# One subtraction of a weight-splitting step is moved from VectorE to GpSimd in the first FFN

**Profile.** How to read it: one execution, slowest core, us unless ns; L and a number is a source line. 1 busy time by engine, 2 the same in 40 slices (tenths; PEclk the granted TensorE clock), 3 DMA queues, 4 the chain that set the end, 5 groups by cost and what they waited for, 6 DMA issues and landing times.

```text
span 1153.0 us, 17892 instructions
## 1 busy us (share of the span) xinstructions
PE 1024.3 (89%) x7682; PEld 967.7 (84%) x7682; DVE 796.4 (69%) x989; ACT 482.3 (42%) x571; POOL 165.2 (14%) x83
## 2 busy tenths in 40 slices
PE   4679478897797989996999899999999899999987
PEld 2368378897797989996988768999998899999987
DVE  4547966775589999786795836664467676666654
ACT  4433310243353435343774325533254454444452
POOL 0279952300113630000000000000000000000000
PEclk8989678998888999999999959999999899999999
DMA  8755442522344666555456626372445355555530
GB/s 288 252 191 190 146 146 73 172 86 73 121 138 153 212 197 207 185 158 133 89 140 156 123 51 143 112 137 87 91 129 183 110 183 183 183 183 183 183 111 37
DMA packets 143759, 170.58 MB, mean 148 GB/s; under 512 B 2784, under 2 KB 133104, under 8 KB 143680
## 3 DMA queue, kind: packets, MB, share of 16 engines
q1 hardware_dynamic: 142032, 165.63, 48.3%
q10 hardware_dynamic: 1200, 2.43, 0.6%
q0 software_dynamic: 448, 1.38, 0.4%
HBM read 168.37 MB, written 1.05 MB: 147 GB/s over the span
## 4 chain that ended last, share of the span: by engine, by line
PE 53%; DVE 13%; ACT 3%; issue 2%; DMA 2%; DVEq 0%; ACTq 0%
PE bank L1013 15%; PE bank L1015 15%; PE bank L1014 15%; DVE wlo L552 4%; PE bank L1426 3%; DVE arena L1874 3%; ACT whi L543 2%; DMA raw<-in_w_in_dram 1%; PE bank L1370 1%; PE bank L1369 1%; DVE arena L1993 1%; DVE arena L1605 1%; DVE arena L1954 1%; PE bank L1047 1%; PE bank L1307 1%
## 5 line engine op out<-in xcount | busy, mean ns | idle before, releaser
L1013 PE MATMUL bank<-hhi,whi 128*128 128x256 f32 (+1 forms) x2000 | 588.7, 294 | 63.5 <-ACT hhi L593 13.9
L1014 PE MATMUL bank<-hlo,whi 128*128 128x256 f32 (+1 forms) x2000 | 580.5, 290 | 0.0
L1015 PE MATMUL bank<-hhi,wlo 128*128 128x256 f32 (+1 forms) x2000 | 580.2, 290 | 0.0
L1013 PEld LDWEIGHTS bank<-hhi,whi 128*128 128x128 f32 x2000 | 391.4, 196 | 74.0 <-issue 66.4
L552 DVE TENSOR_TENSOR wlo<-raw,whi 128x2048 fp32r<-128x2048 f32 x131 | 312.4, 2386 | 156.3 <-ACT whi L543 134.9
L1014 PEld LDWEIGHTS bank<-hlo,whi 128*128 128x128 f32 x2000 | 391.9, 196 | 3.6 <-issue 1.0
L1015 PEld LDWEIGHTS bank<-hhi,wlo 128*128 128x128 f32 x2000 | 391.2, 196 | 2.7
L543 ACT ACTIVATE whi<-raw 128x2048 fp32r<-128x2048 f32 x131 | 250.3, 1912 | 208.1 <-PE bank L1015 136.1
L1874 DVE SCALAR_TENSOR_TENSOR arena<-arena,params 128x256 f32<-128x256 f32 x176 | 83.1, 543 | 13.8 <-ACT arena L743 13.8
L507 POOL TENSOR_TENSOR raw<-raw,small 128x2048 f32<-128x2048 f32 x16 | 64.3, 4017 | 164.2 <-DMA raw<-in_w_ada_dram 164.2
L2240 DVE SCALAR_TENSOR_TENSOR arena<-bank,params,arena 128x255 f32<-128x255 f32 (+1 forms) x88 | 36.4, 476 | 34.2 <-ACT arena L946 34.0
(11 more groups left out here) (310 smaller groups left out, 988.8 us busy)
## 6 DMA issues: line engine op xcount, KB each, us to landing
raw<-in_w_in_dram SPq DMA_DIRECT2D x46, 1024.0 KB, 8.0
raw<-in_w_up_dram SPq DMA_DIRECT2D x44, 1024.0 KB, 5.1
raw<-in_w_ada_dram SPq DMA_DIRECT2D x24, 1024.0 KB, 5.5
raw<-in_w_down_dram SPq DMA_DIRECT2D x22, 1024.0 KB, 4.9
raw<-in_w_branch_dram SPq DMA_DIRECT2D x6, 1024.0 KB, 5.2
raw<-in_w_out_dram SPq DMA_DIRECT2D x4, 1024.0 KB, 5.7
raw<-in_w_o_dram SPq DMA_DIRECT2D x4, 1024.0 KB, 5.1
raw<-in_w_ple_gate_dram SPq DMA_DIRECT2D x4, 1024.0 KB, 5.2
```

Of the source, the lines that this page charges most:

```text
L1013: pe.matmul(o, wh, ah, start=start, stop=False, **kw)
L1014: pe.matmul(o, wh, al, start=False, stop=False, **kw)
L1015: return pe.matmul(o, wl, ah, start=False, stop=stop, **kw)
```

**Starting point.**

- time, median of 3 runs: 1151.95 us (1151.04 to 1160.07)
- span of the profiled execution, its own time: 1153.0 us
- TensorE busy, share of that span: 1024.3 us, 89%
- VectorE busy: 796.4 us, 69%
- ScalarE busy: 482.3 us, 42%
- GpSimd busy: 165.2 us, 14%
- the 131 low-part subtractions on VectorE, mean of one: 2386 ns
- GpSimd's sums of `w_ada` blocks (16 times): product over 2048 elements, then the sum over 1024: 4017 ns, 3064 ns

**Task.**

```python
def conv_ffn(h, w_up, taps, conv_b, w_down, rows):
    a, g = jnp.split(h @ w_up, 2, axis=-1)
    bsz, t, f = g.shape
    ...
    gc = lax.conv_general_dilated(g2, tp[:, :, None, :].astype(g.dtype), (1, 1), 'SAME',
                                  dimension_numbers=('NHWC', 'HWIO', 'NHWC'), feature_group_count=f)
    gc = gc.reshape(bsz, t, f) + conv_b
    return (a * jax.nn.gelu(gc, approximate=False)) @ w_down
...
        ada = jnp.einsum('bd,lde->lbe', jax.nn.silu(c), w_ada) + b_ada[:, None, :]
        x = x + g2 * conv_ffn(h2, w_up[l], conv_w[l], conv_b[l], w_down[l], rows)
```

**Modification.** The eleven `w_down` blocks of the first FFN get their low part on GpSimd. They are counted by a semaphore of their own, and whoever waits for a block's low part (TensorE, and the issue of the load that reuses its `raw` buffer) waits on the count of the engine that made it. VectorE's calls for these blocks return at once. On GpSimd the first four stand in turn with the last four `w_ada` sums.

```diff
+    POOL_LO = {G[f"fd{j}"] for j in range(FFT // 2)}
+
+    def lo_done(g):
+
+        on_pool = g in POOL_LO
+        return ("pool" if on_pool else "dve"), sum((n in POOL_LO) == on_pool for n in range(g + 1))
...
-        w_hi, w_lo = sem("w_hi"), sem("w_lo")
+        w_hi, w_lo = sem("w_hi"), {"dve": sem("w_lo_dve"), "pool": sem("w_lo_pool")}
...
+                    owner, count = lo_done(n_split)
                     n_split += 1
-                    last.append([(w_lo, n_split)])
+                    last.append([(w_lo[owner], count)])
...
+        def split_lo(eng, g, owner="dve"):
+
+            if lo_done(g)[0] != owner:
+                return
+            n = raw_of[g]
+            eng.wait_ge(raw_loaded[n % RING], 16 * (n // RING + 1))
+            eng.wait_ge(w_hi, g + 1)
+            if g >= RING:
+                eng.wait_ge(*multiplied(g - RING))
+            eng.tensor_tensor(wlo[:, g % RING, :], raw[:, n % RING, :], whi[:, g % RING, :].bitcast(F32),
+                              ALU.subtract).then_inc(w_lo[owner], 1)
...
-            for c in range(20, 24):
-                weighted(c, acc_late[:, c % 4, :])
+            for j in range(FFT // 2):
+                split_lo(pool, G[f"fd{j}"], "pool")
+                if j < 4:
+                    weighted(20 + j, acc_late[:, j, :])
...
-                pe.wait_ge(w_lo, g + 1)
+                owner, count = lo_done(g)
+                pe.wait_ge(w_lo[owner], count)
```

More of the change, by code:

```diff
@@ L543, in split_hi @@
             act.activation(whi[:, g % RING, :], raw[:, n % RING, :], ACT.Copy).then_inc(w_hi, 1)
[L545 to L553, removed]
         @block.scalar
```

**Forecast.** TensorE, busy 176.5 of the first FFN's 190.0 us, limited any gain to 13.5 us. About 11 us lost in four w_ada steps and 0 to 4 in seven others made about 12 us slower: 1164 us, range 1153 to 1177.

**Outcome.** Slower: a run takes 1.3% more time than it did.

The changed kernel took 1171.76 us (median of 4 runs, 1166.46 to 1174.39), the kernel before in the same comparison 1156.01 us (1151.04 to 1160.07). The ratio is 1.0134, 95% interval 1.0096 to 1.0173: slower. The profiled execution of the changed kernel has a span of 1164.7 us against 1153.0 us.

What follows compares the result with a forecast made beforehand.

Steps and rivals of the forecast that it cites:

- The price of one block: First FFN, each step: a GpSimd subtraction costs VectorE about 5 us and saves it 2.3, a loss of nearly 3 us.
- The w_ada steps: The four first-FFN steps in which GpSimd sums w_ada blocks, taken as limited by VectorE: about 11 us slower.
- The other steps: The other seven first-FFN steps, where VectorE was expected to stay near TensorE's pace: 0 to 4 us slower.
- The buffer chain: First FFN: low part queued ahead of the w_ada sum starts the next w_down load later, by up to 8 us less slack.
- The other side: GpSimd's subtraction fits into gaps where VectorE waits; the saved 2.27 us counts in the four w_ada steps: about 1143 us.

**Why the prediction was right.**

The main cause, outright: a two-input instruction of GpSimd holds back VectorE's two-input SBUF instructions for its whole length. A subtraction on GpSimd took 4.62 us where VectorE needs 2.28 us for it, and VectorE stood still for most of that. From the gate product of step 0 to the residual the first FFN took 210.0 us instead of 191.9, 18.1 us more. With GpSimd writing zeros for as long instead of subtracting, so that it read nothing (this kernel leaves the low parts of these blocks out), the stretch lost 1.7 us instead of 18.1 us, and the whole time was that of the kernel before (ratio 0.9989, interval 0.9963 to 1.0015).

- **Direction and size.** Forecast were 1164 us against 1151.95 us, 12 us or 1.05% slower; measured were 1171.76 against 1156.01 us, a ratio of 1.0134 (1.0096 to 1.0173). The direction and its reason were right; the sum of 12 us is two thirds of the 18.1 us that the profiled stretch lost.
- **The price of one block.** Forecast: VectorE loses about 5 us to GpSimd's subtraction and saves 2.3 us, nearly 3 us per step. Measured in a w_ada step, one in which GpSimd also sums a w_ada block, and which went from 20.7 us (393.58 to 414.29) to 23.3 us (390.77 to 414.12): the time in which VectorE's instructions were held rose from 6.5 us to 10.6 us (3.6 at the small subtraction of the gate product's low part, 7.0 in the convolution), the subtraction's own 2.2 us were saved, and 0.8 us of waiting for ScalarE, which that subtraction used to fill, came into the open: 4.1 - 2.2 + 0.8 = 2.7, against the 2.6 between the two steps.
- **How it got there.** The forecast read the stretched rows as two engines slowing each other and so took 8.7 us for the subtraction on GpSimd, twice a 4.35 us row of 1024 elements. That row contained a wait: undisturbed, the 1024 elements take 2.47 us, and the 2048 take 4.62 us. The engines take turns, instruction by instruction. The 8.7 us entered no term of the sum, and the estimate of VectorE's loss came out nearly right because it was read from VectorE's own stretched rows. The Trainium skill, in "SBUF — State Buffer", section "Who interferes with whom", states the rule: a VectorE instruction with two SBUF inputs contends with a GpSimd instruction that reads SBUF, not with one that only writes; the lock is exclusive, and the order of issue decides which of the two is blocked. The trace agrees: 4.28 us for the small subtraction under GpSimd's subtraction, 0.69 us under its fill. The Trainium skill's "GPSIMD Engine Reference", section "Elementwise — side-by-side cycle accounting", gives 4497 ns and 2293 ns for a two-input operation over 2048 floats on the two engines; here 4.62 and 2.28 us were measured.
- **The w_ada steps.** Forecast: about 11 us, over four steps. Measured: 7.6 us up to the gate product of step 5. Three steps paid it, 2.4 to 2.6 us each; steps 1 and 2 together took 34.2 us in both kernels. Another 2.2 us came in step 6, in which TensorE, busy throughout, worked off what it was behind, 139 matmuls there instead of 118 (windows of TensorE, before and changed):

```profile
435.14:449.28 14.14, 14.11 (x118) 1.00 0.66 225
...
437.46:453.77 16.31, 16.31 (x139) 1.00 0.59 195
```

- **The other steps, the term that was mis-sized.** Forecast: 0 to 4 us for the other seven. Measured: 8.3 us even without step 6, of which 1.3 are in steps 7 to 9 and 7.0 in the last stretch, from the gate product of step 9 to the residual. There two blocks, not one, fall under one convolution, because the last two w_down blocks are fetched where earlier steps fetch w_up blocks; the convolution took 15.2 us instead of two halves of 3.25 us, and TensorE stood 5.2 us idle behind it. With only these two blocks given back to VectorE the last stretch went from 34.9 to 27.9 us, the value of before, and the kernel took 1.0069 times the time of before. The code showed this place beforehand; the forecast counted one block per step. The range (1153 to 1177 us) was wide enough to hold this miss; that 1164 us came as near as it did is in part luck.
- **Where it was free.** With only the four blocks on GpSimd that are subtracted behind the gate products of steps 6 to 9, the FFN grew by 3.0 us, though VectorE's small subtraction was held some 4.06 us four times: TensorE set the pace there. Of these 3.0 us, 1.5 are TensorE's wait for a small VectorE instruction queued behind the held one. The rest TensorE brought along from step 5, ahead of these blocks, where its mean granted clock was 0.92 instead of 1.00 and 134 matmuls stand in the trace instead of 146.
- **The buffer chain.** The forecast named the chain low part, w_ada sum, next w_down load as a second cost. In the changed kernel that load does go out later, 14.0 us behind the gate product of step 3 (404.79) instead of 10.6 (404.17), but in the w_ada steps ScalarE never waited for a w_down load. The chain came into the open only with the fill, 3.3 us of waiting in two steps.
- **The other side.** The forecast gave 1143 us if GpSimd's work fell into gaps. The fill shows that even where the moved work holds nobody the move gains nothing here: of VectorE's freed time much turned into waits, most of them for ScalarE.

The 1.7 us that remain with the fill were not tried by themselves. The trace places them: steps 1 to 5 took 0.6 us less than before and steps 6 to 9 took 2.3 us more, behind a wait of TensorE for a gate product (3.70 us, ending at 438.07), after which its granted clock stood at 0.50 from 438 to 441 us; in the kernel before it stayed at 1.00 in step 6.

**What to carry to other kernels.**

Before moving work to an idle engine, look whether the two engines hold each other: rows of one that are stretched exactly until the other's instruction ends speak for taking turns, and then the move can cost the fast engine nearly the full length of the instruction on the slow one. A fill of the same length in place of the moved work tells this apart from mere lateness. Read the price of an instruction from an undisturbed row, and count per step how many of the moved instructions fall under one piece of the critical work; the end of this software pipeline held two. Where another engine set the pace the same move cost little (1.5 us for four blocks) and gained nothing.

**What was not expected of the hardware.**

A GpSimd fill of the same tile, 4.7 us long, did not stretch a VectorE subtraction at all (0.69 us), while GpSimd's subtraction stretched it to 4.28 us. A train of short VectorE instructions is held for nearly the whole time: eight of them, 3.25 us undisturbed, took 10.26 us under 8.7 us of GpSimd's work (four instructions in a row, 372.50 to 381.42 in the trace of the changed kernel). VectorE's gate product, which has one input in PSUM, was not held. In the kernel before GpSimd's two-input product of a w_ada sum ran from 393.48 to 397.13 and held VectorE's subtraction of 394.19 until it was over; the gate product lay between, from VectorE's timeline:

```profile
393.58 0.68 DVE L1888 TENSOR_TENSOR arena<-bank,arena 128x512 f32<-128x512 f32 x1
```

It took the same 0.68 us as beside an idle GpSimd. Whether a GpSimd instruction that reads one input holds VectorE was not tried.

After TensorE's idle 5.21 us in the last step its matmuls stood in the trace at 0.41 us instead of 0.28 us for some 3.5 us. Before, within and after that time, from the windows of TensorE (busy and count, clock, DMA share, GB/s):

```profile
520.00:530.00 10.00, 10.00 (x85) 1.00 0.67 172
536.00:539.00 3.00, 3.00 (x16) 0.50 0.99 113
540.00:543.00 3.00, 3.00 (x27) 1.00 1.03 116
```

The granted clock fell from the upper of its two levels, 2.4 GHz, to the lower, 1.2 GHz, and came back: the wait cost a little more than its own length. The length of the wait did not settle by itself whether that happened. In the kernel before the clock stayed at 1.00 after TensorE had waited 3.08 us (until 429.95); with only blocks 5 to 8 on GpSimd it fell to 0.50 after a wait of 2.96 us (until 431.20) in the same step.
